# Layer norms of a two-layer encoder: the application on VectorE alone instead of on three engines

## The chip, the cores and the metric

The kernel runs on one NeuronCore of one Trainium2 chip. The metric is device microseconds of one execution. The kernel before was timed in three runs: median 2498.35 us, lowest 2495.95, highest 2501.69. The profiled execution is a further one, of 2502.84 us.

## The reference, cut to what matters

```python
def layer_norm(x, g, b):
    mu = x32.mean(-1, keepdims=True)
    var = jnp.square(x32 - mu).mean(-1, keepdims=True)
    return (x32 - mu) * lax.rsqrt(var + LN_EPS) * g + b

h = layer_norm(concat(meta, x), ln_in_g, ln_in_b)          # 16 + 512 tokens, 1024 channels
for l in range(2):
    y = token_mixer(h, ...)                                # three mixers, gates, output projection
    h = layer_norm(alpha * h + y, ln1_g[l], ln1_b[l])
    y = hier_moe(h, ...)                                   # router, top-2 of 32 experts
    h = layer_norm(alpha * h + y, ln2_g[l], ln2_b[l])
```

So there are five layer norms: one at the input and two in each of the two layers. All is float32.

## The kernel before, in words

The tokens stand in `h_tok` as five row tiles, tokens on partitions: tile 0 has the 16 meta tokens, tiles 1 to 4 have 128 tokens each, with 1024 channels in the free dimension. `h_tok` lies in the large buffer that the trace calls `arena`. Each engine has its own program and they meet by semaphores. The layer is a hardware loop that runs twice.

A norm has three parts. First the statistics: VectorE writes mean and variance of each token to `mv` (`norm_stats`, L1369, or L1891 and L1894 in the middle of the layer). Then the application, which is what is changed:

- VectorE adds epsilon to the variance of all five tiles (L1376), ScalarE takes the root (L1098, sometimes behind the load of its table), VectorE takes the reciprocal (L1378, result `rstd`) and computes minus mean times `rstd` (L1379, `nbias`).
- ScalarE normalises each tile by one activation with scale and bias (L1102).
- VectorE multiplies the tile by the gain row (L1394), then adds the bias row on the right part of the channels (L1397), and GpSimd adds it on the left part (L564). `BC` sets where the channels are split: 640 on GpSimd and 384 on VectorE in the norms with `split`, 512 and 512 in the others. Gain and bias lie in `lngb`, broadcast over the partitions.

Third, TensorE transposes the tile in eight blocks of 128 channels (L652, `norm_transposes`); it waits for both additions, and from tile 2 on for a PSUM bank pair to come free. ScalarE copies the bank pair out (L1109, L1110). In the norms with `split` (the input norm and the one at the end of each layer) VectorE also computes the rounding remainder of what was copied (`low`, L1386), and that is what frees the bank pair. In the norm in the middle of the layer there is no `low`; there TensorE does 16 small matmuls for the router's logits after each tile (L932), and the router follows on VectorE (L1710 on).

The order on VectorE in a norm with `split` is written out: tile 0, tile 1, tile 2, `low(0)`, tile 3, `low(1)`, tile 4, `low(2)`, `low(3)`, `low(4)`. After the input norm and after the one at the end of a layer all engines drain and meet on SyncE (`end_layer`, `next_layer`); then the next layer starts, with ScalarE splitting weights (L1121), VectorE too (L1407), and the first products (L667). SyncE waits for each finished tile to write it to DRAM (L428), in the last layer to the output (L555). After the middle norm it loads the gain and bias of the next norm (L519). GpSimd scatters the tokens to their experts (L604) and, at the end of a layer, gathers them (L632).

Of the kernel before, what the change touches and what calls it, by code (L numbers as in the profile page):

```python
# [76 lines left out]
BC = (640, 512)  # L77
# [4 lines left out]
def program(nc, a):  # L82
    ctx = ExitStack()
    with ctx:
# [9 lines left out]
        def lsem(name):  # L94
            s = sem(name)
            layer_sems.append(s)
            return s
# [199 lines left out]
        def start_free(eng, who):  # L297
# [4 lines left out]
        l_var, l_sqrt, l_scale, l_x, l_mul, l_add, l_addv, l_t, l_ev, l_lo = [lsem(f"l_{n}") for n in  # L302
            ("var", "sqrt", "scale", "x", "mul", "add", "addv", "t", "ev", "lo")]
# [3 lines left out]
        LATE = [phase_done, pool_last, dve_step, act_step, ln2_in, l_var, l_sqrt, l_scale, l_x, l_mul, l_add, l_addv,  # L307
# [96 lines left out]
        def _(sp):  # L404
# [13 lines left out]
            def each_row_tile(norm):  # L418

                for i in range(NT):  # L420
                    sp.wait_ge(l_add, norm * NT + i + 1)
                    sp.wait_ge(l_addv, norm * NT + i + 1)
                    yield i, TOK[i][1]
# [9 lines left out]
            with sp.Fori(0, DEPTH) as l:  # L433
# [81 lines left out]
                sp.wait_ge(l_add, NT)  # L515
                sp.wait_ge(l_addv, NT)
                sp.wait_ge(l_mul, NT)
# [44 lines left out]
        def _(pool):  # L562
            def add_bias(i, n, cols):
                return pool.tensor_tensor(h_tok[0:n, i, 0:cols], h_tok[0:n, i, 0:cols], lngb[0:n, 1, 0:cols], ALU.add)  # L564

            def norm_bias():

                for i, (_, n) in enumerate(TOK):
                    pool.wait_ge(l_mul, i + 1)
                    add_bias(i, n, BC[0]).then_inc(l_add, 1)  # L570

            pool.wait_ge(ln0_in, 32)
            norm_bias()
            end_layer(pool, "pool")
            with pool.Fori(0, DEPTH) as l:
# [18 lines left out]
                for i, (_, n) in enumerate(TOK):  # L594
                    pool.wait_ge(l_mul, i + 1)
                    add_bias(i, n, BC[1]).then_inc(l_add, 1)

                pool.wait_ge(xs_zeroed, 32)
                pool.wait_ge(l_add, NT)
# [35 lines left out]
                pool.wait_ge(ln2_in, 32)  # L635
                for i, (_, n) in enumerate(TOK):
                    pool.wait_ge(l_mul, NT + i + 1)
                    add_bias(i, n, BC[0]).then_inc(l_add, 1)
# [4 lines left out]
        def _(pe):  # L643
            def norm_transposes(first, split, then=None):

                for i, (t0, n) in enumerate(TOK):
                    pe.wait_ge(l_add, first + i + 1)
# [439 lines left out]
        def _(act):  # L1087
# [8 lines left out]
            def norm_root(n):  # L1096
                act.wait_ge(l_var, n)
                act.activation(rstd[:, :], rstd[:, :], ACT.Sqrt).then_inc(l_sqrt, 1)  # L1098

                act.wait_ge(l_scale, n)  # L1100
                for i, (_, m) in enumerate(TOK):
                    act.activation(h_tok[0:m, i, :], h_tok[0:m, i, :], ACT.Identity, bias=nbias[0:m, i:i + 1],  # L1102
                                   scale=rstd[0:m, i:i + 1]).then_inc(l_x, 1)

# [255 lines left out]
        def _(dve):  # L1360
# [13 lines left out]
            def norm_apply(n_sq, split):  # L1374

                dve.tensor_scalar(rstd[:, :], mv[:, :, 1], EPS, None, ALU.add).then_inc(l_var, 1)  # L1376
                dve.wait_ge(l_sqrt, n_sq)
                link(dve.reciprocal(rstd[:, :], rstd[:, :]))  # L1378
                dve.scalar_tensor_tensor(nbias, mv[:, :, 0], -1.0, rstd[:, :], ALU.mult, ALU.mult).then_inc(l_scale, 1)  # L1379
# [11 lines left out]
                for i, (_, n) in enumerate(TOK):  # L1391
                    q = NT * (n_sq - 1) + i + 1
                    dve.wait_ge(l_x, q)
                    dve.tensor_tensor(h_tok[0:n, i, :], h_tok[0:n, i, :], lngb[0:n, 0, :], ALU.mult).then_inc(l_mul, 1)  # L1394
                    dve.wait_ge(l_mul, q)
                    o = h_tok[0:n, i, BC[0 if split else 1]:DM]
                    dve.tensor_tensor(o, o, lngb[0:n, 1, BC[0 if split else 1]:DM], ALU.add).then_inc(l_addv, 1)  # L1397
                    if split and i >= 2:
                        low(i - 2)
# [635 lines left out]
```

## Time and profile before

| | |
|---|---|
| median of three runs | 2498.35 us |
| profiled execution, its own time | 2502.84 us |
| its span in the trace | 2501.1 us |
| PE busy | 2081.7 us (83%) |
| DVE busy | 938.1 us (38%) |
| ACT busy | 602.8 us (24%) |
| POOL busy | 128.2 us (5%) |
| DMA moved | 289.46 MB, mean 116 GB/s |

PE is TensorE's matmuls, DVE is VectorE, ACT is ScalarE, POOL is GpSimd, SP is SyncE. A letter q behind an engine's name is its sequencer. Times in rows are microseconds; "mean ns" is nanoseconds. In a timeline row the first number is the start, the second the duration (of all instructions merged in the row, where it ends in x2 or more), then engine, line, operation, what it writes and what it reads with shapes, and in brackets how long the engine sat idle before and what ended that. PEclk is the clock granted to TensorE, 1.00 for 2.4 GHz and 0.50 for 1.2 GHz.

### The profile page before, as it was taken

To read this page: it belongs to the slowest core of one execution; us is meant where nothing else is said; L and a number is where in the kernel's file an instruction comes from. 1 tells how busy PE (TensorE), PEld (TensorE's weight loads), DVE (VectorE), ACT (ScalarE), POOL (GpSimd) and SP (SyncE) were. 2 spreads that over 40 slices of the span, in tenths; PEclk is the share of its full clock that TensorE was granted. 3 is DMA by queue.
4 is the path that set the end of the run, shared out by engine and by line. 5 is a ranking of instruction groups with operands and counts; after the bars stand their busy time and mean duration, and the time that the engine had idled before them with its cause. 6 is when DMAs were issued, how large, how long until landed. Compare 5 with 4: busy or idle time off the path is not lost.

```text
span 2501.1 us, 33999 instructions
## 1 busy us (share of the span) xinstructions
PE 2081.7 (83%) x13034; PEld 1580.8 (63%) x13035; DVE 938.1 (38%) x2111; ACT 602.8 (24%) x1131; POOL 128.2 (5%) x176
## 2 busy tenths in 40 slices
PE   5988999979999639778955997999979999549992
PEld 4976699769999613222314976699769999513331
DVE  6557435552224510000025557435652224500006
ACT  3234543311122200000003234543311112200002
POOL 2000000100000110000012000000100000210003
PEclk9999899979999669999986999899979999669995
DMA  6270002122210078888634110002122210086323
GB/s 225 68 278 1 1 35 86 52 86 85 84 50 34 17 287 279 325 318 330 232 103 158 61 68 1 1 35 86 52 102 68 84 60 25 21 305 222 117 75 112
DMA packets 80547, 289.46 MB, mean 116 GB/s; under 512 B 7104, under 2 KB 11456, under 8 KB 72368
## 3 DMA queue, kind: packets, MB, share of 16 engines
q1 hardware_dynamic: 65616, 208.72, 23.4%
q0 software_dynamic: 7456, 55.05, 5.8%
q10 hardware_dynamic: 7360, 24.12, 3.2%
q8 instruction: 76, 1.25, 0.2%
q14 instruction: 39, 0.32, 0.0%
HBM read 248.09 MB, written 39.78 MB: 115 GB/s over the span
## 4 chain that ended last, share of the span: by engine, by line
PE 68%; DMA 16%; DVE 9%; issue 3%; ACT 2%; POOL 1%; DVEq 1%; POOLq 1%; SPq 0%; ACTq 0%
PE ps L667 31%; DMA arena<-in_w_moe 15%; PE ps L906 7%; PE ps L997 4%; PE ps L876 3%; PE ps L977 3%; PE ps L984 3%; PE ps L783 3%; PE ps L725 2%; PE ps L808 2%; PE ps L758 1%; PE ps L932 1%; PE ps L809 1%; PE ps L796 1%; DVE arena L1394 1%
## 5 line engine op out<-in xcount | busy, mean ns | idle before, releaser
L667 PE MATMUL ps<-hT_hi,w_hi 128*128 128x264 f32 x2144 | 454.4, 293 | 45.0 <-DVE w_lo L1407 23.7
L667 PE MATMUL ps<-hT_hi,w_lo 128*128 128x264 f32 x2144 | 441.7, 288 | 0.0
L667 PE MATMUL ps<-hT_lo,w_hi 128*128 128x264 f32 x2144 | 441.5, 288 | 0.0
L667 PEld LDWEIGHTS ps<-hT_hi,w_hi 128*128 128x128 f32 x2144 | 341.1, 192 | 55.3 <-issue 24.4
L667 PEld LDWEIGHTS ps<-hT_lo,w_hi 128*128 128x128 f32 x2144 | 337.6, 191 | 0.0
L667 PEld LDWEIGHTS ps<-hT_hi,w_lo 128*128 128x128 f32 x2144 | 337.3, 191 | 0.0
L1407 DVE TENSOR_TENSOR w_lo<-arena,w_hi 128x1024 fp32r<-128x1024 f32 x134 | 163.2, 1219 | 358.5 <-ACT w_hi L1290 264.8
L906 PE MATMUL ps<-arena 128*128 x768 | 183.3, 393 | 16.5 <-DVEq L370 16.5
L977 PE MATMUL ps<-arena 128*64 128x512 f32 x704 | 167.3, 631 | 31.9 <-DMA arena<-in_w_moe 26.1
L984 PE MATMUL ps<-arena 128*64 128x512 f32 x704 | 160.7, 610 | 21.6 <-DMA arena<-in_w_moe 21.6
L997 PE MATMUL ps<-arena 128*64 128x512 f32 x704 | 161.2, 611 | 17.8 <-DMA arena<-in_w_moe 11.2
L906 PEld LDWEIGHTS ps<-arena 128*128 128x128 f32 x768 | 145.6, 194 | 40.2 <-issue 16.9
L652 PE MATMUL ps<-cst,arena 128*128 128x128 f32 (+1 forms) x200 | 44.2, 393 | 133.6 <-POOL arena L564 129.0
L1121 ACT ACTIVATE w_hi<-arena 128x1024 fp32r<-128x1024 f32 x74 | 78.2, 1059 | 311.4 <-PE ps L667 301.2
L977 PEld LDWEIGHTS ps<-arena 128*64 128x64 f32 x704 | 53.2, 145 | 142.1 <-issue 126.0
L1290 ACT ACTIVATE w_hi<-arena 128x1024 fp32r<-128x1024 f32 x48 | 50.7, 1057 | 360.4 <-PE ps L667 360.4
L652 PEld LDWEIGHTS ps<-cst,arena 128*128 128x128 f32 (+1 forms) x200 | 36.7, 225 | 139.7 <-issue 99.1
L984 PEld LDWEIGHTS ps<-arena 128*64 128x64 f32 x704 | 50.4, 140 | 118.0 <-issue 117.4
L997 PEld LDWEIGHTS ps<-arena 128*64 128x64 f32 x704 | 50.4, 140 | 113.3 <-issue 113.3
L1909 DVE TENSOR_TENSOR arena<-arena,ps 128x512 f32<-128x512 f32 x22 | 15.1, 688 | 219.8 <-PE ps L984 219.8
L1325 ACT ACTIVATE arena<-ps 128x1024 f32<-128x1024 f32 x24 | 24.6, 1025 | 301.7 <-PE ps L964 202.3
L783 PE MATMUL ps<-arena 128*128 128x16 f32 (+6 forms) x256 | 75.3, 411 | 24.2 <-DVE bn L1498 22.6
(294 smaller groups left out, 2513.9 us busy)
## 6 DMA issues: line engine op xcount, KB each, us to landing
arena<-in_w_moe SPq DMA_DIRECT2D x42, 2048.0 KB, 8.7
arena<-in_w_in SPq DMA_DIRECT2D x28, 2048.0 KB, 7.6
arena<-in_w_moe POOLq DMA_DIRECT2D x18, 2048.0 KB, 11.3
moe_rows<-e SPq DMA_DIRECT2D x2, 6400.0 KB, 33.1
arena<-in_w_branch SPq DMA_DIRECT2D x12, 1024.0 KB, 5.0
arena<-moe_rows ACTq DMA_DIRECT2D x48, 256.0 KB, 8.5
moe_rows<-arena ACTq DMA_DIRECT2D x44, 256.0 KB, 6.1
arena<-in_w_out SPq DMA_DIRECT2D x4, 2048.0 KB, 7.8
```

The source lines that it names most:

```text
L652: mm = pe.transpose(ps[:, 4 + 2 * (i % 2) + k // 4, P * (k % 4):P * (k % 4) + n], h_tok[0:n, i, P * k:P * k + P], ident[0:n, 0:n])
L667: mm = pe.matmul(ps[:, bank + b, 0:HALF], w[:, q % 2, k, :], h[:, k, HALF * b:HALF * b + HALF], start=(k == 0 and x == 0), stop=(k == KD - ...
L725: mm = pe.matmul(ps[0:m, 3 + 2 * c + hf, 0:HALF], qA[:, h, t0:t0 + m], kA[c][:, h, HALF * hf:HALF * hf + HALF], start=True, stop=True)
L783: mm = pe.matmul(ps[0:m, 3 + n % 4, at:at + w], qB[:, h % 4, t0:t0 + m], kB[h // 4][:, 0, k0:k0 + w], start=True, stop=True)
L876: mm = pe.matmul(ps[0:m, bank, 256 * d:256 * d + 129], sC[h % 2][0:n, at:at + m], vC[0:n, j, h, :], start=(x == 0), stop=(x == len(js) - 1))
L906: mm = pe.matmul(ps[:, s + 2 + b, 0:HALF], wbw[hf][:, k, P * c:P * c + P], arena[:, bass.ds(t * (4 * L) + (Y + k * L + HALF * b), HALF)], ...
L977: mm = pe.matmul(ps[lane_rows(lane), 0, :], xeT[:, k, lane_rows(lane)], weights(lane, 0, DE * k, DE), start=(k == 0), stop=(k == KD - 1))
L984: mm = pe.matmul(ps[lane_rows(lane), 1, :], xeT[:, k, lane_rows(lane)], weights(lane, 1, DE * k, DE), start=(k == 0), stop=(k == KD - 1))
L997: mm = pe.matmul(ps[lane_rows(lane), 5 + hf, :], hidT[:, k, lane_rows(lane)], weights(lane, 2, DM * k + 512 * hf, 512), start=(k == 0), st ...
L1121: act.activation(chunk_split(w_hi, q), chunk_source(q), ACT.Copy).then_inc(w_split_hi, 1)
L1290: act.activation(chunk_split(w_hi, NU + u + 2), chunk_source(NU + u + 2), ACT.Copy).then_inc(w_split_hi, 1)
L1407: dve.tensor_tensor(chunk_split(w_lo, q), chunk_source(q), chunk_split(as_f32(w_hi), q), ALU.subtract).then_inc(w_split_lo, 1)
```

## The change

GpSimd and ScalarE no longer take part in applying a norm, except for ScalarE's root. For each tile VectorE runs two fused instructions: (x - mean) * gain, then (that) * rstd + bias. The first one of tile 0 is placed ahead of the wait for the root. `nbias` is not computed any more, and the semaphores `l_scale`, `l_x`, `l_mul` and `l_add` go, with the waits on them in SyncE, GpSimd and TensorE.

```diff
@@ -74,7 +74,6 @@
 Z = Y + 3 * 4 * L
 W = Z + 5392
 ARENA = W + 5952
-BC = (640, 512)
 SAVED = 16 * NT
 HTOK = 6 * SLOT + 6656
 
@@ -299,12 +298,12 @@
                 eng.sem_inc(s, n)
 
 
-        l_var, l_sqrt, l_scale, l_x, l_mul, l_add, l_addv, l_t, l_ev, l_lo = [lsem(f"l_{n}") for n in
-            ("var", "sqrt", "scale", "x", "mul", "add", "addv", "t", "ev", "lo")]
-
-
-
-        LATE = [phase_done, pool_last, dve_step, act_step, ln2_in, l_var, l_sqrt, l_scale, l_x, l_mul, l_add, l_addv,
+        l_var, l_sqrt, l_addv, l_t, l_ev, l_lo = [lsem(f"l_{n}") for n in
+            ("var", "sqrt", "addv", "t", "ev", "lo")]
+
+
+
+        LATE = [phase_done, pool_last, dve_step, act_step, ln2_in, l_var, l_sqrt, l_addv,
                 l_t, l_ev, l_lo]
 
 
@@ -418,7 +417,6 @@
             def each_row_tile(norm):
 
                 for i in range(NT):
-                    sp.wait_ge(l_add, norm * NT + i + 1)
                     sp.wait_ge(l_addv, norm * NT + i + 1)
                     yield i, TOK[i][1]
 
@@ -512,9 +510,7 @@
                     sp.dma_start(slot[1 - hf][:, :, :], wo[:, :, 512 * hf:512 * hf + 512]).then_inc(slot_in[1 - hf], 16)
 
 
-                sp.wait_ge(l_add, NT)
                 sp.wait_ge(l_addv, NT)
-                sp.wait_ge(l_mul, NT)
                 for i, n in enumerate(("ln2_g", "ln2_b")):
                     sp.dma_start(lngb[:, i, :], a[n][bass.ds(l, 1), :].broadcast_to([P, DM])).then_inc(ln2_in, 16)
 
@@ -560,17 +556,6 @@
 
         @block.gpsimd
         def _(pool):
-            def add_bias(i, n, cols):
-                return pool.tensor_tensor(h_tok[0:n, i, 0:cols], h_tok[0:n, i, 0:cols], lngb[0:n, 1, 0:cols], ALU.add)
-
-            def norm_bias():
-
-                for i, (_, n) in enumerate(TOK):
-                    pool.wait_ge(l_mul, i + 1)
-                    add_bias(i, n, BC[0]).then_inc(l_add, 1)
-
-            pool.wait_ge(ln0_in, 32)
-            norm_bias()
             end_layer(pool, "pool")
             with pool.Fori(0, DEPTH) as l:
 
@@ -591,12 +576,7 @@
                             pool.affine_select(out=blk, in_=blk, compare_op=ALU.is_ge, fill=0.0, base=0,
                                                pattern=[[sgn, n]], channel_multiplier=-sgn).then_inc(c_sel, 1)
                 pool.wait_ge(par_in, 80)
-                for i, (_, n) in enumerate(TOK):
-                    pool.wait_ge(l_mul, i + 1)
-                    add_bias(i, n, BC[1]).then_inc(l_add, 1)
-
                 pool.wait_ge(xs_zeroed, 32)
-                pool.wait_ge(l_add, NT)
                 pool.wait_ge(l_addv, NT)
                 pool.wait_ge(r_dst, 1)
                 for i, (_, n) in enumerate(TOK):
@@ -632,10 +612,6 @@
                         pool.indirect_dma_start(
                             out=gath[0:n, i, k, :], out_offset=None, in_=xs,
                             in_offset=bass.IndirectOffsetOnAxis(ap=dst[0:n, i, k:k + 1], axis=0)).then_inc(gathered[i], 16)
-                pool.wait_ge(ln2_in, 32)
-                for i, (_, n) in enumerate(TOK):
-                    pool.wait_ge(l_mul, NT + i + 1)
-                    add_bias(i, n, BC[0]).then_inc(l_add, 1)
                 end_layer(pool, "pool")
 
 
@@ -644,7 +620,6 @@
             def norm_transposes(first, split, then=None):
 
                 for i, (t0, n) in enumerate(TOK):
-                    pe.wait_ge(l_add, first + i + 1)
                     pe.wait_ge(l_addv, first + i + 1)
                     if i >= 2:
                         pe.wait_ge(l_lo if split else l_ev, i - 1)
@@ -1097,11 +1072,6 @@
                 act.wait_ge(l_var, n)
                 act.activation(rstd[:, :], rstd[:, :], ACT.Sqrt).then_inc(l_sqrt, 1)
 
-                act.wait_ge(l_scale, n)
-                for i, (_, m) in enumerate(TOK):
-                    act.activation(h_tok[0:m, i, :], h_tok[0:m, i, :], ACT.Identity, bias=nbias[0:m, i:i + 1],
-                                   scale=rstd[0:m, i:i + 1]).then_inc(l_x, 1)
-
             def norm_evacuate(first, to):
                 for i, (t0, n) in enumerate(TOK):
                     act.wait_ge(l_t, first + i + 1)
@@ -1374,9 +1344,13 @@
             def norm_apply(n_sq, split):
 
                 dve.tensor_scalar(rstd[:, :], mv[:, :, 1], EPS, None, ALU.add).then_inc(l_var, 1)
-                dve.wait_ge(l_sqrt, n_sq)
-                link(dve.reciprocal(rstd[:, :], rstd[:, :]))
-                dve.scalar_tensor_tensor(nbias, mv[:, :, 0], -1.0, rstd[:, :], ALU.mult, ALU.mult).then_inc(l_scale, 1)
+                def centred(i):
+                    n, o = TOK[i][1], h_tok[0:TOK[i][1], i, :]
+                    link(dve.scalar_tensor_tensor(o, o, mv[0:n, i, 0:1], lngb[0:n, 0, :], ALU.subtract, ALU.mult))
+
+                def scaled(i):
+                    n, o = TOK[i][1], h_tok[0:TOK[i][1], i, :]
+                    dve.scalar_tensor_tensor(o, o, rstd[0:n, i:i + 1], lngb[0:n, 1, :], ALU.mult, ALU.add).then_inc(l_addv, 1)
 
                 def low(i):
 
@@ -1389,12 +1363,11 @@
                     ins.then_inc(l_lo, 1)
 
                 for i, (_, n) in enumerate(TOK):
-                    q = NT * (n_sq - 1) + i + 1
-                    dve.wait_ge(l_x, q)
-                    dve.tensor_tensor(h_tok[0:n, i, :], h_tok[0:n, i, :], lngb[0:n, 0, :], ALU.mult).then_inc(l_mul, 1)
-                    dve.wait_ge(l_mul, q)
-                    o = h_tok[0:n, i, BC[0 if split else 1]:DM]
-                    dve.tensor_tensor(o, o, lngb[0:n, 1, BC[0 if split else 1]:DM], ALU.add).then_inc(l_addv, 1)
+                    centred(i)
+                    if i == 0:
+                        dve.wait_ge(l_sqrt, n_sq)
+                        link(dve.reciprocal(rstd[:, :], rstd[:, :]))
+                    scaled(i)
                     if split and i >= 2:
                         low(i - 2)
                 if split:
```

## Rows read from the trace of the kernel before

**Rows 1.** the page's chain of waits over the whole span, by engine

```profile
PE 68%; DMA 16%; DVE 9%; issue 3%; ACT 2%; POOL 1%; DVEq 1%; POOLq 1%; SPq 0%; ACTq 0%
```

**Rows 2.** timeline of the input norm: start, us, engine, line, operation, shapes, idle before

```profile
12.65 0.17 DVE L1376 TENSOR_SCALAR rstd<-mv 128x5 f32<-128x5 f32 x1 [1.43 <-DMA lngb<-in_ln_in_b]
...
13.09 0.19 DVE L1378 RECIPROCAL rstd<-rstd 128x5 f32<-128x5 f32 x1 [0.27 <-ACT rstd L1098]
...
16.16 4.46 POOL L564 TENSOR_TENSOR arena<-arena,lngb 16x640 f32<-16x640 f32 x2 [15.48 <-DVE arena L1394]
16.52 1.21 DVE L1394 TENSOR_TENSOR arena<-arena,lngb 128x1024 f32<-128x1024 f32 x1
17.76 3.27 DVE L1397 TENSOR_TENSOR arena<-arena,lngb 128x384 f32<-128x384 f32 x1
...
22.68 0.35 DVE L1386 TENSOR_TENSOR hT_lo<-ps,hT_hi 128x64 fp32r<-128x64 f32 x2
22.94 2.29 DVE L1394 TENSOR_TENSOR arena<-arena,lngb 128x1024 f32<-128x1024 f32 x1
...
28.39 1.91 POOL L564 TENSOR_TENSOR arena<-arena,lngb 128x640 f32<-128x640 f32 x1 [1.16 <-DVE arena L1394]
28.82 1.28 DVE L1386 TENSOR_TENSOR hT_lo<-ps,hT_hi 128x512 fp32r<-128x512 f32 x2
...
30.36 1.97 PE L652 MATMUL ps<-cst,arena 128*128 128x128 f32 x8 [1.10 <-POOL arena L564]
...
33.48 1.29 DVE L1386 TENSOR_TENSOR hT_lo<-ps,hT_hi 128x512 fp32r<-128x512 f32 x2 [1.78 <-ACT hT_hi L1110]
```

**Rows 3.** stretches: us, busy of each engine, PEclk, DMA share, GB/s

```profile
30.00:31.00 1.00, 0.64 (x3) 0.65 (x4) 0.69 (x2) 0.38 (x1) 0.30 (x1) 1.00 0.03 12
```

**Rows 4.** fused VectorE instructions of the same form elsewhere: two lines, all their instances

```profile
L1934 DVE SCALAR_TENSOR_TENSOR arena<-arena,r x10: 1273/1284/1285, 1298.3 to 2471.6; 128x1024 f32<-128x1024 f32 x8, 16x1024 f32<-16x1024 f32 x2
...
L1935 DVE SCALAR_TENSOR_TENSOR arena<-arena,r x10: 1273/1285/1285, 1299.6 to 2472.9; 128x1024 f32<-128x1024 f32 x8, 16x1024 f32<-16x1024 f32 x2
```

**Rows 5.** timeline: a linked pair of them

```profile
1303.32 1.28 DVE L1934 SCALAR_TENSOR_TENSOR arena<-arena,r 128x1024 f32<-128x1024 f32 x1 [0.90 <-DMA arena<-moe_rows,dst]
...
1304.64 1.28 DVE L1935 SCALAR_TENSOR_TENSOR arena<-arena,r 128x1024 f32<-128x1024 f32 x1
```

**Rows 6.** timeline of the middle norm of layer 0

```profile
832.09 0.17 DVE L1376 TENSOR_SCALAR rstd<-mv 128x5 f32<-128x5 f32 x1
...
832.53 0.19 DVE L1378 RECIPROCAL rstd<-rstd 128x5 f32<-128x5 f32 x1 [0.27 <-ACT rstd L1098]
...
840.35 1.94 PE L652 MATMUL ps<-cst,arena 128*128 128x128 f32 x8 [0.85 <-DVE arena L1397]
...
843.29 1.97 PE L652 MATMUL ps<-cst,arena 128*128 128x128 f32 x8
...
848.33 1.95 PE L652 MATMUL ps<-cst,arena 128*128 128x128 f32 x8
...
855.08 6.88 PE L932 MATMUL ps<-w_r,hT 128*128 128x36 f32 x32
```

**Rows 7.** clock in two stretches of it

```profile
832.00:833.00 1.00, 0.00 (x0) 0.00 (x0) 0.58 (x4) 0.24 (x2) 0.00 (x0) 0.84 0.00 0
838.00:862.00 24.00, 22.64 (x120) 21.99 (x120) 9.83 (x8) 6.69 (x12) 6.96 (x5) 0.50 0.12 44
```

**Rows 8.** timeline of the norm that ends layer 0

```profile
1320.14 0.17 DVE L1376 TENSOR_SCALAR rstd<-mv 128x5 f32<-128x5 f32 x1
...
1321.93 0.19 DVE L1378 RECIPROCAL rstd<-rstd 128x5 f32<-128x5 f32 x1 [1.61 <-ACT rstd L1098]
...
1342.33 1.29 DVE L1386 TENSOR_TENSOR hT_lo<-ps,hT_hi 128x512 fp32r<-128x512 f32 x2 [1.79 <-ACT hT_hi L1110]
```

**Rows 9.** chain of waits where layer 1 begins: start, us, what

```profile
1344.91 4.31 issue
```

**Rows 10.** a stretch inside the expert loop of layer 0

```profile
1030.00:1040.00 10.00, 5.15 (x20) 1.89 (x18) 0.69 (x1) 1.02 (x1) 0.53 (x1) 0.70 0.84 315
```

## The prediction

> **What bounds the kernel now.** I read the chain of waits on the page first. TensorE makes up 68% of it, transfers 16% and VectorE 9% [rows 1]. VectorE's share is small, but it lies in a few places where TensorE stands still, and the five norms are among them. So I read each kind of norm in the timeline, asking which instruction ends last there. The page's busy shares (POOL 5%, DVE 38%) say nothing of this.
>
> In the input norm VectorE and GpSimd are in each other's way. The multiplication by the gain takes 1.21 us undisturbed, and 2.29 us when a GpSimd addition runs beside it. The addition on 384 channels, started at 17.76, takes 3.27 us: it ends at 21.03, just after two GpSimd additions that fill 16.16 to 20.62 [rows 2]. Transposes (PE L652) then wait for GpSimd: the last ones start at 30.36, behind an addition that ends at 28.39 + 1.91 = 30.30. The norm ends with `low(4)` at 33.48 + 1.29 = 34.77, which is 21.68 after the reciprocal starts (13.09) and 22.12 after the epsilon addition (12.65) [rows 2]. The norm that ends a layer has the same shape: from the reciprocal at 1321.93 to 1342.33 + 1.29 = 1343.62 are 21.69 us, and from the epsilon addition 23.48, because ScalarE loads a table in between [rows 8].
>
> The middle norm is different. From the transposes of tile 1 at 840.35 on, TensorE runs without a gap: tile 2 at 843.29, tile 3 at 848.33, the last logits from 855.08 to 861.96 [rows 6]. What sets the end is therefore only when tile 1 may start, and that is 840.35 - 832.53 = 7.82 us after the reciprocal.
>
> **The price of the new instruction.** The trace has the same form elsewhere: the fused multiply and add of the expert results, with two float32 inputs in SBUF, a scalar per partition and 1024 channels. Twenty instances take 1.27 to 1.29 us, 16 partitions no less than 128 [rows 4]. Two that are linked by a semaphore start 1.32 us apart [rows 5]. Two without a link overlap a little: `low(0)`, 0.35 us from 22.68, is followed at 22.94, 0.09 before its end [rows 2]; I take 0.08. So a tile costs 1.32 + 1.20 = 2.52 us of VectorE. The bounds: not under 1.21, the plain multiplication of the same size [rows 2], and not over 2.56, twice the row. I take 1.28, since form, size and engine are the same. GpSimd is idle then, so nothing blocks it.
>
> **The norm with split, from the reciprocal (R).** Before R, `centred(0)` starts about 0.10 after the start of the epsilon addition and ends 1.27 later; with the link R can be 1.41 after that start. In the input norm R was 0.44 after it, so it moves back by 0.97. At the end of a layer R was 1.79 after it [rows 8], so the table load hides `centred(0)` and R stays. After R: `scaled(0)` ends at 1.51 (0.23 for the reciprocal and its link, 1.28), `scaled(1)` at 4.03, `scaled(2)` at 6.55, `low(0)` to 6.82, `scaled(3)` at 9.34, `low(1)` to 10.54, `scaled(4)` at 13.06, `low(2)` to 14.26 (1.28 for a `low` [rows 2]). Transposes of tile 4 need the bank that `low(2)` frees, so they start at 14.33. From their start to the end of `low(4)` were 34.77 - 30.36 = 4.41 us [rows 2], which stay: the end is 18.74 after R. Earlier transposes and copies fit between (tile 3 starts at 10.6, is copied by 13.7, and `low(3)` runs at 14.18). What is late next is thus VectorE's own queue, then TensorE, no more GpSimd.
> Input norm: 21.68 - 18.74 - 0.97 = 1.97 us. Norm at a layer's end: 21.69 - 18.74 = 2.95 us, twice 5.90. Both stand on the path: the engines meet behind them. SyncE's saves and output writes are issued as tiles finish; `scaled(4)` ends some 4 us earlier than the last GpSimd addition did, so they are not last.
>
> **The middle norm.** R moves back by 0.97 as above. Tile 1 may start at 4.03 + 0.06 = 4.09 after it, where it was 7.82: 7.82 - 4.09 - 0.97 = 2.76 us, twice 5.52. TensorE's work behind it must stay without a gap: tile 2 would start 2.94 after tile 1, at 7.03, and `scaled(2)` ends at 6.55; tile 3 at 12.07 against 9.07. So it does. The saving goes to the router, the scatter and the first expert weights, each waiting for the one before. The clock is 0.50 over this stretch, and it fell between 832 and 833, where the mean is 0.84 [rows 7]; tile 0 would start at about 835.1, after the fall, so I leave TensorE's durations as they are.
>
> **Parts at nothing.** The removed waits in SyncE, GpSimd and TensorE named semaphores that came with `l_addv` or earlier. GpSimd goes to its scatter wait or the end of the layer earlier, and is released by others there. ScalarE's five activations per norm go; it has gaps there. `nbias` was an instruction on 128x5 elements like the epsilon addition (0.17 us [rows 2]); it lay between the reciprocal and ScalarE's first activation, inside the old stretches of 21.68 and 7.82 us. The new link wait in `centred(i)` holds VectorE for 0.04 us, with `scaled(i)` and then `low` queued behind it, and it is in the sum.
>
> **Sum.** 1.97 + 5.90 + 5.52 = 13.4 us. The profiled execution takes 2502.84 us with a span of 2501.1, so its successor would show a span of 2487.7 and a time of 2489.4. The median of the runs is 4.5 us lower than the profiled execution; from 2498.35 the forecast is 2485.0 us.
>
> **Rivals.**
> The entry of a layer takes its part back. In layer 1 the chain has 4.31 us at 1344.91 for which it shows no release [rows 9]; if something with a time of its own ends this stretch, a transfer for example, an earlier norm only lengthens it. At the input it would be the weights; but the queues are nearly empty at 30 to 31 (share 0.03 [rows 3]), before the new end of the norm at about 32.8. For it speaks that nothing is known of the 4.31, against it the empty queues. It takes 1.97 + 2.95: gain 8.5, 2489.9 us.
>
> The expert loop gives less time back than it gets. It is paced by weights that arrive, and the clock dips in it: 0.70 in 1030 to 1040, where TensorE is busy 5.15 of 10 us [rows 10]. An earlier start shifts arrivals against matmuls; one more such stretch at 0.50 costs up to another 5 us. Two more leave a gain of 3.4 (2495.0 us, no change that can be told), four more would end at 2504.9.
>
> VectorE takes the fused form at half rate. At 2.56 us each, R comes at 2.70 after the epsilon addition, nine instructions behind it add 11.5 us, and a norm with split ends 18.74 + 11.5 + 2.70 = 33.0 after it: 10.8 us later than the input norm's 22.12 and 9.5 later than 23.48, twice. In the middle norm tile 3's transposes wait for `scaled(3)`, 18.0 after R, and start 20.8 after the epsilon addition against 848.33 - 832.09 = 16.2: 4.6 later, twice. Sum 39 us, 2537 us. It decides from about 1.7 us an instruction: some 35 of them are on the path (nine in three norms, four in two), and 13.4 / 35 is 0.4. Against it stand twenty rows of 1.28 us.
> The Trainium skill, page "Vector Engine (DVE) Microarchitecture Reference", section "Points that are easy to get wrong", says that this instruction with two SBUF sources that are not bf16 runs at half throughput. By that rule the sum would be this rival's; the rows of 1.28 us for 1024 float32 elements, beside 1.21 us for the plain multiplication, disagree with it.
>
> TensorE keeps its full clock in the middle norm, since it idles some 3 us less before it. Then its 21.6 us from tile 1 on halve, and VectorE's `scaled(4)` at 11.6 after R is late instead; the end would be about 16 after R instead of 25.7, 9.6 us more twice: 2465.8 us. The fall at 832 to 833 speaks against it.
>
> **How the numbers follow.** Forecast 0.74, layer entry 0.11, expert loop down to no change 0.07, the same beyond four stretches 0.02, half rate 0.03, full clock 0.03. The three runs lie 5.7 us apart, and prices between 1.21 and 1.32 an instruction move the sum by 2 to 3 us, so the forecast's own range is 2480 to 2490. The range reaches to the layer-entry case and a part of the others: 2477 to 2494. A change of 0.2% is 5 us, about the least that can be told here. Faster: 0.74 + 0.11 + 0.03 = 0.88; same 0.07; slower 0.05.
>
> **What the profile after would show.** Fused instructions of 1.28 us with `arena` and `lngb` as inputs, 50 of them; no POOL arithmetic in the norms; 18.7 us from the reciprocal to the end of `low(4)`; tile 1's transposes of the middle norm 4.1 us after it, and no gap on TensorE behind them; last transposes released by VectorE. Wrong would be: instructions over 1.4 us, a gap on TensorE in the middle norm, a stretch at 1344.91 longer than 4.3 us, or expert loops (from the end of the router to the gather) longer than before by more than 3 us.

## The result and the profile after

The changed kernel takes 2465.68 us in the median of five runs (2461.2 to 2474.99), the kernel before 2498.35 us in five runs (2495.41 to 2501.69). The ratio is 0.9872, 95% interval 0.9831 to 0.9913, that is 32.7 us less, between 22 and 42. The forecast was 2485.0 us with a range from 2477 to 2494. The sign was right; the size was not, and the time lies below the range. The profiled execution took 2474.99 us with a span of 2473.3 us, 27.8 less than the span of before.

Page of the kernel after, the chain of waits by engine:

```profile
PE 69%; DMA 14%; DVE 9%; issue 3%; ACT 2%; POOL 1%; DVEq 1%; SPq 0%; ACTq 0%; POOLq 0%
```

It says as little as that of before [rows 1]. What happened stands in the norms. The fused instructions of the kernel after, grouped by line and form (count, then busy us and mean ns of one, then idle time before them):

```profile
L1353 DVE SCALAR_TENSOR_TENSOR arena<-arena,rstd,lngb 128x1024 f32<-128x1024 f32 x20 | 25.7, 1285 | 0.7
L1349 DVE SCALAR_TENSOR_TENSOR arena<-arena,mv,lngb 128x1024 f32<-128x1024 f32 x20 | 25.5, 1275 | 0.0
L1353 DVE SCALAR_TENSOR_TENSOR arena<-arena,rstd,lngb 16x1024 f32<-16x1024 f32 x5 | 6.4, 1272 | 0.2
L1349 DVE SCALAR_TENSOR_TENSOR arena<-arena,mv,lngb 16x1024 f32<-16x1024 f32 x5 | 6.3, 1265 | 0.0
```

There are fifty, and their means are 1.27 to 1.29 us, as priced from [rows 4]. None is stretched, as an addition of 3.27 us and a multiplication of 2.29 us were beside GpSimd's work [rows 2]. (The Trainium skill, page "SBUF — State Buffer", section "Who interferes with whom", says that VectorE and GpSimd share one pair of ports, and that while one engine has it the other can't use it. By that rule an instruction of VectorE is free of this where GpSimd does nothing in SBUF; these groups agree.)

The input norm and the norm that ends layer 0, timeline of the kernel after (columns as in the rows of before):

```profile
12.78 0.17 DVE L1346 TENSOR_SCALAR rstd<-mv 128x5 f32<-128x5 f32 x1 [1.12 <-DMA lngb<-in_ln_in_b]
...
14.16 0.19 DVE L1369 RECIPROCAL rstd<-rstd 128x5 f32<-128x5 f32 x1
...
31.62 1.29 DVE L1360 TENSOR_TENSOR hT_lo<-ps,hT_hi 128x512 fp32r<-128x512 f32 x2 [2.05 <-ACT hT_hi L1080]
...
1307.46 0.17 DVE L1346 TENSOR_SCALAR rstd<-mv 128x5 f32<-128x5 f32 x1
...
1309.31 0.19 DVE L1369 RECIPROCAL rstd<-rstd 128x5 f32<-128x5 f32 x1 [0.51 <-ACT rstd L1073]
...
1326.77 1.29 DVE L1360 TENSOR_TENSOR hT_lo<-ps,hT_hi 128x512 fp32r<-128x512 f32 x2 [2.04 <-ACT hT_hi L1080]
```

`low(4)` ends at 32.91, which is 18.75 after the reciprocal and 20.13 after the epsilon addition, where 22.12 were before [rows 2]: 1.99 us saved. At the end of layer 0 it is again 18.75 after the reciprocal, and 20.60 after the epsilon addition instead of 23.48 [rows 8]: 2.88 us, twice.

The middle norm of layer 0, timeline of the kernel after, up to the first instruction of the router:

```profile
829.19 0.19 DVE L1369 RECIPROCAL rstd<-rstd 128x5 f32<-128x5 f32 x1
...
833.26 1.97 PE L627 MATMUL ps<-cst,arena 128*128 128x128 f32 x8 [1.48 <-DVE arena L1353]
...
836.23 1.97 PE L627 MATMUL ps<-cst,arena 128*128 128x128 f32 x8
...
837.99 2.21 PE L907 MATMUL ps<-w_r,hT 128*128 128x36 f32 x16
840.03 1.07 PE L627 MATMUL ps<-cst,arena 128*128 128x128 f32 x8
...
843.55 3.66 PE L907 MATMUL ps<-w_r,hT 128*128 128x36 f32 x32
...
847.25 0.59 DVE L1683 TENSOR_TENSOR lg<-ps,rowp 16x36 f32<-16x36 f32 x5 [6.50 <-PE ps L907]
```

Tile 1 starts 4.07 us after the reciprocal. The epsilon addition is at 827.81, so tile 1 comes 5.45 us after it instead of 840.35 - 832.09 = 8.26 [rows 6]: 2.81 us saved, as forecast. But then eight transposes that took 1.94 to 1.97 us take 1.07, and the last 32 small matmuls take 3.66 us where they took 6.88 [rows 6]. From tile 1 to the router there are 847.25 - 833.26 = 13.99 us; before there were 862.00 - 840.35 = 21.65. That is 7.66 us more, and 7.70 in layer 1.

The reason stands in the granted clock. Stretches of the kernel after (us, busy of PE, PEld, DVE, ACT and POOL, PEclk, DMA share, GB/s):

```profile
828.00:829.00 1.00, 0.00 (x0) 0.00 (x0) 1.00 (x1) 0.21 (x1) 0.00 (x0) 0.72 0.00 0
829.00:838.00 9.00, 5.77 (x41) 5.24 (x42) 8.82 (x9) 1.42 (x4) 0.00 (x0) 0.50 0.01 2
838.00:839.00 1.00, 1.00 (x8) 1.00 (x7) 1.00 (x2) 0.76 (x2) 0.00 (x0) 0.66 0.00 0
839.00:847.00 8.00, 8.00 (x75) 8.00 (x74) 1.72 (x2) 3.77 (x6) 0.00 (x0) 1.00 0.39 131
```

A mean between 0.50 and 1.00 in one microsecond dates the change of level: 0.72 is 0.44 us at 1.00 (2.4 GHz) and the rest at 0.50 (1.2 GHz), so the clock fell at 828.44. In the same way it rose at 838.68 (0.66), 10.24 us later. Before it fell at 832.68 (0.84) and stayed at 0.50 [rows 7].

| from, to | before, us | after, us | saved |
|---|---|---|---|
| input norm, epsilon addition to the end of `low(4)` | 22.12 | 20.13 | 1.99 |
| norm at a layer's end, the same, twice | 23.48 | 20.60 | 5.76 |
| middle norm, epsilon addition to tile 1, twice | 8.26 | 5.45 | 5.62 |
| middle norm, tile 1 to the router, layers 0 and 1 | 21.65 each | 13.99, 13.95 | 15.36 |
| everything else in the span | | | -0.9 |
| span | 2501.1 | 2473.3 | 27.8 |

The first three lines sum to 13.4 us. The fourth is what the forecast lacked. "Everything else" has terms of both signs: 2.4 us less between the input norm and the first middle norm, 2.1 more in the expert loop of layer 0, and others up to 1.0. The chain at the entry of layer 1 has 3.15 us of issue at 1329.11 (4.31 before [rows 9]); two more profiles of the kernel after, e4 and e11 below, have 3.87 and 3.69 there.

### The profile page after: what moved, and what is told of

It reads as the page before. It is cut to its first block, busy times and chain, and to the rows that moved or that the text cites. A ratio compares the mean times of both kernels' runs of the same rounds, so it can differ in the third digit from the quotient of the medians.

```text
span 2473.3 us, 33907 instructions
## 1 busy us (share of the span) xinstructions
PE 2069.5 (84%) x13034; PEld 1568.1 (63%) x13035; DVE 934.3 (38%) x2106; ACT 573.6 (23%) x1106; POOL 80.0 (3%) x151
## 4 chain that ended last, share of the span: by engine, by line
PE 69%; DMA 14%; DVE 9%; issue 3%; ACT 2%; POOL 1%; DVEq 1%; SPq 0%; ACTq 0%; POOLq 0%
PE ps L642 31%; DMA arena<-in_w_moe 13%; PE ps L881 7%; PE ps L972 4%; PE ps L952 4%; PE ps L851 3%; PE ps L959 3%; PE ps L758 3%; PE ps L700 2%; PE ps L783 2%; PE ps L733 1%; PE ps L784 1%; DVE arena L1353 1%; PE ps L771 1%; DVE arena L1349 1%
## 5 line engine op out<-in xcount | busy, mean ns | idle before, releaser
L642 PE MATMUL ps<-hT_hi,w_hi 128*128 128x264 f32 x2144 | 455.1, 294 | 43.3 <-DVE w_lo L1380 22.1
L642 PE MATMUL ps<-hT_hi,w_lo 128*128 128x264 f32 x2144 | 442.1, 288 | 0.0
L642 PE MATMUL ps<-hT_lo,w_hi 128*128 128x264 f32 x2144 | 441.6, 288 | 0.0
L642 PEld LDWEIGHTS ps<-hT_hi,w_hi 128*128 128x128 f32 x2144 | 341.6, 192 | 53.5 <-issue 24.4
L642 PEld LDWEIGHTS ps<-hT_lo,w_hi 128*128 128x128 f32 x2144 | 337.9, 191 | 0.0
L642 PEld LDWEIGHTS ps<-hT_hi,w_lo 128*128 128x128 f32 x2144 | 337.5, 192 | 0.0
L881 PE MATMUL ps<-arena 128*128 x768 | 183.4, 394 | 16.5 <-DVEq L369 16.5
```

Of the source, the lines that this page charges most:

```text
L642: mm = pe.matmul(ps[:, bank + b, 0:HALF], w[:, q % 2, k, :], h[:, k, HALF * b:HALF * b + HALF], start=(k == 0 and x == 0), stop=(k == KD - ...
L881: mm = pe.matmul(ps[:, s + 2 + b, 0:HALF], wbw[hf][:, k, P * c:P * c + P], arena[:, bass.ds(t * (4 * L) + (Y + k * L + HALF * b), HALF)], ...
```

## The experiments

**Theories.** P, position: the transposes and logits now begin some 4.8 us after the clock's fall instead of 7.7, and from there the same work brings the clock back, where before it didn't. I, idle time: the clock comes back because TensorE idles less ahead of the norm (from 827.78 to 838.47 before, 10.7 us; from 823.51 to 830.74 after, 7.2 us). E, engines: it comes back because GpSimd and ScalarE no longer work beside it. Each kernel adds wait, removes it, or moves it, and each has two middle norms to be read. In the sections below "stretch" is from the epsilon addition of the middle norm to the router's first instruction: 29.91 us in both layers before, 19.44 and 19.40 after. Every ratio is to the kernel before as timed in the same set of runs; its median there was 2502.2 us for e1 to e4, 2499.74 for e5 to e8 and 2497.74 for e9 to e11.

**One half of the change each.** e1 takes the fused instructions in the input norm and at a layer's end alone, e2 in the middle norm alone, the rest as before:

```diff
+FUSED = {True: True, False: False}      # e1; {True: False, False: True} in e2
                 for i, (_, n) in enumerate(TOK):
+                    if FUSED[split]:
+                        centred(i)
+                        ...
+                        scaled(i)
+                    else:
                         q = ...
                         dve.wait_ge(l_x, q)
```

> The fused pair only in the three norms with split; the middle norm as before. Both theories of the missed size agree on the apply itself: 1.97 + 2 x 2.95 = 7.9 us less than before. Theory position (the extra gain of the change comes from TensorE's clock rising inside the middle norm): the middle norm keeps its clock at 0.50 from the fall on and its 29.9 us from the epsilon addition to the router, so the total gain is 6 to 10 us. Rival loop (the extra gain comes from the expert loops meeting their weights otherwise after an earlier start): the extra is there in good part, gain 15 us or more.

e1 took 2494.18 us, ratio 0.9959 (0.9923 to 0.9996), which is 10 us less, between 1 and 19; the first two lines of the table give 7.8. The stretch stayed 29.91 us in both layers. Its clock through the middle norm of layer 0, stretch of e1:

```profile
828.00:857.00 29.00, 22.65 (x120) 22.00 (x120) 13.79 (x13) 11.43 (x16) 9.38 (x5) 0.50 0.09 37
```

The fused norms elsewhere do nothing to the clock in the middle.

> The fused pair only in the two middle norms; the norms with split as before. Apply alone: 2 x 2.76 = 5.5 us. Theory position: the clock rises some 10 us after its fall in each middle norm, the stretch from the epsilon addition to the router is 19.4 us instead of 29.9, gain 18 to 24 us, i.e. most of the change. Rival loop: gain 5 to 8 us.

e2 took 2482.22 us, ratio 0.9933 (0.9898 to 0.9969), 17 us less, between 8 and 26; its span is 24.4 below that of before. The stretches are 18.26 and 19.35 us. Stretches of e2 around fall and rise in layer 0:

```profile
827.00:828.00 1.00, 0.00 (x0) 0.00 (x0) 0.97 (x6) 0.00 (x0) 0.00 (x0) 0.69 0.00 0
...
837.00:838.00 1.00, 1.00 (x17) 0.91 (x15) 1.00 (x2) 0.84 (x2) 0.00 (x0) 0.69 0.00 0
838.00:845.00 7.00, 7.00 (x67) 7.00 (x66) 4.17 (x4) 3.10 (x6) 0.00 (x0) 1.00 0.24 81
```

So the extra belongs to the middle norm and needs nothing of the others. In layer 0 the clock fell at 827.38 here, before the norm, and tile 1 started at 834.75, 7.37 us after the fall: the clock rose all the same, 10.24 us after the fall. That is close to the 7.67 of before, where it didn't.

**Only a wait added to the kernel before.** e3 runs a statistics instruction that has already been done (mean and variance of tile 1) three more times ahead of the middle norm, some 1.2 us; nothing else differs from before:

```diff
                 link(ins)
+                for _ in range(3):
+                    link(dve.bn_aggr(mv[:, 1, :], bn[:, 1, :]))
                 norm_apply(1, False)
```

> The kernel before, with three more repeats of one tile's mean and variance (about 1.0 us) ahead of the epsilon addition of each middle norm, nothing else. Tile 1's transposes start 8.7 us after the clock's fall instead of 7.7 (4.8 after the change). Theory position (the rise depends on where the same sequence of transposes and logits falls against the clock, and not on how long TensorE idled): the clock can come back during the logits, and the kernel gets faster, by 8 to 16 us, though work is added. Rival idle (a longer idle time keeps the clock down) and rival GpSimd (its additions beside TensorE keep the clock down): no rise, 2.0 us slower.

It took 2492.72 us, ratio 0.9955 (0.9912 to 0.9998): 11 us less than before, between 0.5 and 22, with work added and none removed. Timeline of e3:

```profile
836.53 1.94 PE L652 MATMUL ps<-cst,arena 128*128 128x128 f32 x8 [0.84 <-DVE arena L1397]
...
841.24 1.89 PE L932 MATMUL ps<-w_r,hT 128*128 128x36 f32 x16
```

And stretches of e3:

```profile
827.00:828.00 1.00, 0.00 (x0) 0.00 (x0) 0.90 (x4) 0.00 (x0) 0.00 (x0) 0.80 0.00 0
...
841.00:842.00 1.00, 1.00 (x11) 1.00 (x9) 1.00 (x2) 0.55 (x2) 1.00 (x1) 0.87 0.00 0
842.00:850.00 8.00, 8.00 (x75) 8.00 (x74) 2.09 (x2) 4.00 (x7) 2.08 (x2) 1.00 0.42 130
```

The fall is at 827.60, tile 1 starts 8.93 us after it, and the clock rises at 841.26. The stretches are 21.90 and 21.88 us instead of 29.91. TensorE idles 1.2 us longer than before (822.76 to 834.65), so I falls; GpSimd adds beside it (POOL column) and ScalarE normalises as before, so E falls as the cause too. What e3 changed is where the transposes lie after the fall.

**The kernel after, with waits.** The same repeats ahead of the middle norm of the kernel after: seven in e9, nine in e5, eleven in e6.

```diff
                 link(ins)
+                for _ in range(9):        # 7 in e9, 11 in e6
+                    link(dve.bn_aggr(mv[:, 1, :], bn[:, 1, :]))
                 norm_apply(1, False)
```

> The changed kernel with nine more repeats of one tile's mean and variance (about 3.0 us) ahead of the epsilon addition of each middle norm, so that tile 1's transposes start about 7.8 us after the clock's fall, where they stood before the change. Position: no rise in the middle norm, the stretch from the epsilon addition to the router goes back to about 27 us (it is 19.4), the kernel is 3 + 7.6 us slower per middle norm, some 20 us slower than the changed one, near 0.995 of the kernel before. Rival GpSimd (its additions kept the clock down): the clock rises all the same, only 6 us slower than the changed kernel.

> As the one before with eleven repeats (about 3.7 us), so tile 1 starts about 8.5 us after the fall, near where the clock came back in the kernel before with an added wait (8.9). Position: the clock rises again, about 13.6 us after its fall, the stretch is 19 to 20 us, and the kernel is 13 us or so faster than with nine repeats although it does more. Rival idle (the longer TensorE idles, the less likely a rise): no rise, 1.3 us slower than with nine.

A repeat takes 0.40 us with its link in these traces (2.81 us for the seven of e9), so nine are 3.6 us, more than I had meant: tile 1 came 8.66 and 8.54 us after the fall, in e6 9.30 and 11.76. The clock rose in all four norms. Stretches of e5 in layer 0, and then of e6:

```profile
824.00:825.00 1.00, 0.00 (x0) 0.00 (x0) 0.93 (x3) 0.00 (x0) 0.00 (x0) 0.85 0.00 0
...
838.00:839.00 1.00, 1.00 (x10) 1.00 (x8) 1.00 (x2) 0.66 (x2) 0.00 (x0) 0.83 0.00 0
```

```profile
828.00:829.00 1.00, 0.00 (x0) 0.00 (x0) 0.93 (x3) 0.00 (x0) 0.00 (x0) 0.77 0.00 0
...
842.00:843.00 1.00, 1.00 (x11) 1.00 (x9) 1.00 (x2) 0.40 (x1) 0.00 (x0) 0.90 0.00 0
```

e5 fell at 824.70 and rose at 838.34; its stretches are 19.24 and 19.30 us. e6 fell at 828.54 and rose at 842.20; 18.93 and 19.39 us. e5 took 2481.89 us (0.9931, 0.9899 to 0.9962), e6 2475.96 (0.9932, 0.9891 to 0.9973). The loss of the rise that was expected of e5 didn't come. That is no evidence for I, though: TensorE idles 10.9 us in e5 (819.95 to 830.85) and 11.7 in e6, longer than the 10.7 of before. The miss left P with a hole: no kernel without GpSimd's and ScalarE's part had yet been seen to lose the clock. e9 was made to hit the position of before.

> The changed kernel with seven repeats (2.8 us; the one with nine repeats added 3.6, more than meant) ahead of the epsilon addition of each middle norm. Tile 1's transposes start some 7.6 us after the fall, where both middle norms of the kernel before stood (7.7 and 7.8) and where the kernel with only the norms with split changed stood (7.7 and 7.9), all without a rise; with a start 8.5 and 8.7 after the fall the clock came back. Position: no rise before the router, the stretch is about 27 us, 15 us slower in all than with nine repeats although it waits less. If the fused form on VectorE alone makes the rise (rival GpSimd or ScalarE beside TensorE): a rise as in all the other variants of the changed kernel, stretch 19.3.

Stretches of e9:

```profile
844.00:845.00 1.00, 0.00 (x0) 0.00 (x0) 0.90 (x4) 0.00 (x0) 0.00 (x0) 0.85 0.00 0
...
848.00:875.00 27.00, 22.68 (x120) 22.00 (x120) 12.53 (x18) 5.96 (x11) 0.00 (x0) 0.50 0.11 39
```

Timeline of e9:

```profile
852.44 1.97 PE L627 MATMUL ps<-cst,arena 128*128 128x128 f32 x8 [1.48 <-DVE arena L1353]
...
867.20 6.88 PE L907 MATMUL ps<-w_r,hT 128*128 128x36 f32 x32
```

The fall is at 844.70, tile 1 starts 7.74 us after it (7.85 in layer 1), and there is no rise: the last 32 small matmuls take 6.88 us again, as in [rows 6], and both stretches are 27.13 us. They end 7.7 us later than the 19.4 of after, beside the wait itself. e9 took 2491.84 us, ratio 0.9966 (0.9936 to 0.9996). Between e9 and e5 there are two repeats, 0.8 us, and e5 with the longer wait has the lower ratio, though the two intervals overlap; the rows tell them apart. E falls with this for good: nothing works beside TensorE here that doesn't in the kernel after, and the clock stays at 0.50.

All middle norms without filler matmuls, in the order of where tile 1 starts after the fall:

| kernel | tile 1 after the fall, us | rise after the fall, us | stretch, us |
|---|---|---|---|
| after; e4; e11 (both layers) | 4.78 to 4.99 | 10.24 | 19.35 to 19.45 |
| e2, layer 1 | 4.98 | 10.24 | 19.35 |
| e2, layer 0 | 7.37 | 10.24 | 18.26 |
| before (both) | 7.67, 7.78 | none | 29.91 |
| e1 (both) | 7.71, 7.86 | none | 29.91 |
| e9 (both) | 7.74, 7.85 | none | 27.13 |
| e5 (both) | 8.66, 8.54 | 13.64, 13.66 | 19.24, 19.30 |
| e3 (both) | 8.93, 8.98 | 13.66, 13.64 | 21.90, 21.88 |
| e6 (both) | 9.30, 11.76 | 13.66, 17.06 | 18.93, 19.39 |

Six norms in three profiles, between 7.67 and 7.86, have no rise; fourteen in seven other profiles do, on both sides of them. What follows: the position of this work after the fall decides, and it isn't that earlier is better. What on the chip makes these positions special isn't shown; nor is how sharp the border between 7.37 and 7.67 is, since one norm alone stands at 7.37, and its fall lay closer than usual behind TensorE's last instruction (2.38 us at 825.00 to 827.38; 4.7 to 5.0 is usual, and only layer 1 of e6 has 2.46 as well).

**The kernel after, again.** e4 and e11 are the kernel after, unchanged, on the chips of the others.

> The changed kernel once more, unaltered, for a second profile: does the clock rise in both middle norms again, at the same distance from its fall (10.2 us), and is the spread of its times (2461 to 2475) one of the expert loops? Theory position: same rise in both, stretch 19.4 us. If the rise were a matter of chance from one execution to the next, one of the two middle norms would show 27 us instead.

> The changed kernel unaltered, on the same chip as the other two, for the comparison. Position: as in its two profiles so far, tile 1 starts 4.8 us after the fall and the clock rises 10.2 us after it in both middle norms; stretch 19.4. Ratio to the kernel before 0.983 to 0.993.

Medians 2473.88 and 2476.23 us, ratios 0.9873 (0.9817 to 0.9929) and 0.9906 (0.9875 to 0.9937). All four middle norms have the rise 10.24 us after the fall and stretches of 19.35 to 19.45. So the extra is no accident of one execution. (The Trainium skill, page "TensorE: Matmul & The Clock Gate", section "Part 1: The HAM clock gate (the "warmup" mystery)", says that the throttled clock is the default and activity releases it, and that how many matmuls run slow before that varies from run to run of one kernel. The first half the traces agree with: TensorE idles ahead of every fall at the start of these norms, and the clock stays down until it works again. The second they don't show at this place: over three profiles and two layers the rise comes at the same point.)

**Keeping the clock up with filler matmuls.** If the clock is worth 7.7 us a norm, work that does nothing might hold it. e8 adds transposes of a constant to the kernel before: 68 ahead of tile 0 of the middle norm and 6 behind it; they go to a part of PSUM that nothing reads. e10 has 62 and 14 in the kernel after; e7 has 44 and 10, and others in the norms with `split` (6 ahead of tile 0, behind a wait for the root, 8 between tiles, 18 at the end) and 16 at the start of a layer.

```diff
+            def spin(n):
+                for _ in range(n):
+                    pe.transpose(ps[:, 3, 0:P], ident, ident)
...
             def norm_transposes(first, split, then=None):
+                if not split:
+                    spin(68)              # 62 in e10
                 for i, (t0, n) in enumerate(TOK):
...
+                    if not split and i == 0:
+                        spin(6)           # 14 in e10
```

> The kernel before, its three-engine norms unchanged, with 68 filling transposes ahead of tile 0 of each middle norm and 6 behind it. This is the clock alone, without the change. Position or any theory by which the extra gain is the clock's: the clock stays at 1.00 in the middle norm, the stretch from the epsilon addition to the router falls from 29.9 to about 23 us (the additions of GpSimd then set the pace), 12 to 16 us faster than the kernel before. Otherwise same time as before.

Stretches of e8:

```profile
836.00:837.00 1.00, 1.00 (x10) 0.97 (x10) 1.00 (x1) 0.34 (x2) 0.81 (x1) 0.77 0.00 0
837.00:839.00 2.00, 2.00 (x10) 1.64 (x9) 1.97 (x3) 0.00 (x0) 0.43 (x1) 0.50 0.00 0
...
840.00:851.00 11.00, 10.66 (x97) 10.31 (x94) 5.02 (x4) 5.11 (x9) 3.89 (x3) 0.96 0.27 95
...
850.00:851.00 1.00, 1.00 (x8) 1.00 (x7) 0.00 (x0) 0.00 (x0) 0.00 (x0) 0.60 0.27 98
```

The clock still fell, at 836.54, but was back at 839.96. It fell once more at 850.20 (0.60), and there TensorE was not idle: since 847.20 it had run the last 32 small matmuls, busy for all of each microsecond. In layer 1 the same happens at 2154.08. Busy time in the trace is thus not by itself what holds the clock. The stretches are 22.13 and 22.08 us, with tile 1 no earlier than before (8.26 after the epsilon addition) and GpSimd and ScalarE at work. 2488.58 us, ratio 0.9953 (0.9912 to 0.9994), 12 us less than before. So the clock alone, without one line of the change, gives 7.8 us a norm. In e8 and e3 together the fourth line of the table stands by itself.

> The changed kernel with filling transposes in the middle norm alone: 62 ahead of tile 0 (a filler takes 0.113 us, so 7 us) and 14 behind it. Clock held: no fall between the projection and the router, stretch 16.5 to 17.5 us instead of 19.4, 4 to 6 us faster than the changed kernel. If the fillers cost elsewhere what they give (the version with fillers in all norms had the stretch of 17.9 but was not faster in all): same time as the changed kernel or slower.

Stretch of e10 over the whole middle norm of layer 0:

```profile
820.00:843.00 23.00, 21.41 (x203) 20.31 (x202) 17.77 (x31) 8.06 (x14) 0.00 (x0) 1.00 0.13 40
```

Here the clock held until 843.68, in the last small matmuls, 0.5 us ahead of the router; in layer 1 it fell only behind the router's start. The stretches are 17.97 and 17.81 us, 1.5 less than after and a little above the 16.5 to 17.5 expected. 2473.25 us, ratio 0.9907 (0.9882 to 0.9932), beside 0.9906 for the kernel after in the same set of runs: twice 1.5 us can't be told there, and the 4 to 6 us expected didn't show.

> The changed kernel with idle TensorE time filled by transposes of the identity into an unused PSUM bank, whose results nobody reads: 44 ahead of tile 0 of the middle norm and 10 behind it, and in the norms with split 6 ahead, 8 between tiles, 18 behind, 16 at the start of a layer. If the clock is held at 2.4 GHz there, the middle norm ends when VectorE does (stretch 16 to 18 us instead of 19.4, whatever the position), the norm with split loses 0.9 us in its last transposes and the first matmuls of a layer run at full clock (2 to 3 us each): 5 to 12 us faster than the changed kernel. If filling does not hold the clock, the fillers only delay the tiles: 0 to 5 us slower than it.

The middle norms were as short, 17.87 and 17.86 us, but e7 took 2487.07 us, ratio 0.9978 (0.9945 to 1.0011). That interval lies above all three of the kernel after, so e7 is slower than it and not 5 to 12 us faster as expected. Its profiled execution, one of its shortest (2480.26 us), shows only a part of this. Its span is 5.3 us longer than that of after, and the layer-1 section from the norm that ends layer 0 to the middle norm takes 831.0 us instead of 817.5. In it, a stretch of the attention of e7:

```profile
1530.00:1581.00 51.00, 42.41 (x159) 26.29 (x160) 20.60 (x81) 19.09 (x78) 0.00 (x0) 0.50 0.00 0
```

The half clock lasts 51 us there. The same stretch of the kernel after:

```profile
1530.00:1581.00 51.00, 38.20 (x207) 23.47 (x206) 26.85 (x93) 20.19 (x81) 0.00 (x0) 0.70 0.00 1
```

A mean of 0.70 is 30.6 us at half clock. e9 shows more of it in the attention of layer 0, one stretch of e9 and then the same of the kernel before:

```profile
237.00:309.00 72.00, 61.07 (x230) 39.91 (x230) 28.53 (x100) 24.08 (x94) 0.00 (x0) 0.50 0.00 1
```

```profile
237.00:309.00 72.00, 60.31 (x350) 41.44 (x348) 35.10 (x124) 32.25 (x121) 0.00 (x0) 0.79 0.00 1
```

Before, 0.79 in 72 us is 30 us at half clock; in e9 it is all 72, and its middle norm of layer 0 begins at 846.99 where that of after does at 827.81, only 2.8 us of which are the wait; that is why its profiled execution (2505.42 us) is longer than its median. Nothing in e9 differs from the kernel after ahead of this place. The length of that stretch varies between executions, then, and why is open. Whether e7's fillers lengthened theirs or it only happened isn't settled either, and so what makes e7 slower stays open.

**Do the medians follow the rows?** Worked out from the stretches, the waits and 7.8 us for the norms with `split`, against the measured gain (ratio times the median of before in that set of runs):

| kernel | from rows, us | measured, us (interval) |
|---|---|---|
| e1 | 7.8 | 10 (1 to 19) |
| e2 | 22.2 | 17 (8 to 26) |
| e3 | 13.6 | 11 (0.5 to 22) |
| e5 | 21.9 | 17 (9 to 25) |
| e6 | 20.5 | 17 (7 to 27) |
| e7 | 31.9 | 5 (-3 to 14) |
| e8 | 15.6 | 12 (1 to 22) |
| e9 | 7.8 | 8 (1 to 16) |
| e10 | 31.8 | 23 (17 to 30) |
| after (and e4, e11) | 28.7 | 33, 32, 23 |

For e3: (29.91 - 21.90 - 1.2) + (29.91 - 21.88 - 1.2) = 13.6. For after: 13.4 + 15.4 = 28.8, less rounding. All intervals but two hold the number from the rows: the interval of e10 ends 2 us short of it, and that of e7 18 us short; e7's fillers outside the middle norms aren't priced in it. The three medians of after lie around theirs. With intervals of 6 to 14 us to either side this bears the size out only roughly; the rows carry it.

## Why the prediction was wrong

**What held.** The price of the fused instruction (1.28 us; measured 1.27 to 1.29). The chain after the reciprocal in a norm with `split` (18.74; 18.75 in both). The reciprocal 1.41 us after the epsilon addition (1.38), and its place unmoved where ScalarE loads a table (1.85 instead of 1.79). Tile 1 of the middle norm 4.09 us after the reciprocal (4.07). The parts of the sum: 1.97, 5.90 and 5.52 forecast, 1.99, 5.76 and 5.62 measured; 13.4 us in both.

**The step that failed** is the last sentence on the middle norm: "tile 0 would start at about 835.1, after the fall, so I leave TensorE's durations as they are". From the rows it follows only that the norm would still begin at half clock, and it did. I took [rows 7] to say that it would also end there. But the row showed one outcome of one placement: TensorE was busy 22.64 of 24 us, and yet the clock didn't come back; that work of this kind can bring it back, and which placement does, wasn't asked. The change moves just that placement, by 2.8 us. What the runs showed in its place: 7.66 and 7.70 us saved by the rise (after), gone again when a wait restores the old position (e9: 27.13 us, no rise), and to be had without the change (e3: 21.90 and 21.88, e8: 22.13 and 22.08). That is 15.4 us, more than all that the sum had. Two other weak points beside it: the step read one profile, where the clock of a stretch is not a constant of the code, and the range had no room below 2477 though a rival stood at 2465.8.

**The rivals.** The one on the full clock named a time of 2465.8, which the median hits, but it isn't what happened: it had TensorE keep the clock, because it idles less, for 9.6 us twice. The clock fell as before (828.44, 4.93 us after TensorE's last instruction at 823.51; before 4.90 after 827.78), the first 10.24 us after it went at half clock, and idling less isn't the reason (e3, e5, e6). That the median hits its time is luck: its gain of 9.6 instead of 7.7 us a norm is 4 us too much in all, and the median happens to lie 4 us below the sum of the rows. Its price for a clock that does hold was fair: e10, with fillers, has stretches of 17.97 and 17.81 us, which is 9.2 and 9.3 us a norm beyond the 2.8 of the sum.

The layer entry gave nothing back: the first product of layer 1 (L642) starts 6.73 us after `low(4)` (1334.79 - 1328.06) where it was 8.12 (1351.74 - 1343.62), and the input norm's saving of 1.99 reaches the first product too (36.55, before 38.64). The expert loops took 2.07 us more in layer 0 and 0.30 more in layer 1, within the 3 us that the prediction allowed; the first of them is a part of the price of the rival on the expert loop. Half rate is refuted by fifty rows of 1.28 us.

**What stays open.** Why work of this kind brings the clock back from 4.8, 7.4 and 8.5 us after the fall but not from 7.7. What sets the length of the half clock in the attention (27 to 72 us in these profiles). And how much of the 32.7 us in the first comparison, over the 28.8 of the rows, is more than its uncertainty of 10.

## What to carry to other kernels

Where a change shifts work that lies in a stretch at half clock, the durations of that work aren't fixed: read where the stretch begins, where the work starts after it, and put "the clock comes back within it" beside the forecast with its own price, the matmuls' time at half less that at full clock from the point of the rise. Test it by shifting: a wait of a microsecond ahead of the norm told more than removing any work, and here it made the kernel faster (e3, 11 us). Before crediting a change with a gain larger than its sum, look for a part of it that can be had without the change.

## What the runs showed of the hardware

- Six middle norms in which TensorE works nearly without a pause for some 20 us (22.65 us busy of 29 in e1) stay at 1.2 GHz to their end; fourteen with the same instructions reach 2.4 GHz after 10 to 17 us, by their place after the fall. A longer wait can bring the clock back (e3 against before, e5 against e9).
- A transposing filler takes 0.11 us at full clock (62 in 6.93 us in e10). 62 and 14 of them kept the clock up through the norm to its last 0.5 us (e10); 68 and 6 in the slower-paced norm of before didn't quite, but the clock was down only from 836.54 to 839.96, and again from 850.20 (e8).
- The clock can fall while TensorE is busy: at 850.20 in e8, after 3 us of nothing but small matmuls (36 columns) without a pause.
- One section of the attention, with the same instructions, was at half clock for 30 of 72 us in one profile and for all 72 in another.
